# Sample attention, RWKV preparation and RWKV chunks in one block, and prompt attention outputs made turned

**Profile.** How to read it: one execution, slowest core, us unless ns; L and a number is a source line. 1 busy time by engine, 2 the same in 40 slices (tenths; PEclk the granted TensorE clock), 3 DMA queues, 4 the chain that set the end, 5 groups by cost and what they waited for, 6 DMA issues and landing times. The chain is left out here.

```text
span 809.2 us, 22494 instructions; the slowest of 8 cores (800.7 to 809.2 us)
## 1 busy us (share of the span) xinstructions
PE 755.0 (93%) x9588; PEld 685.2 (85%) x9588; DVE 416.0 (51%) x1120; ACT 289.3 (36%) x685; POOL 68.3 (8%) x99
## 2 busy tenths in 40 slices
PE   5999999999999885998899999999979899999995
PEld 4999999975666245986899999999969799999995
DVE  4696668451534155677454555555562314666302
ACT  5822121104343154322445454454322215444201
POOL 0014230000122000000111011101000000000000
PEclk9999999999899696999999999999989989999998
DMA  8524322306011122435300000000079638888862
GB/s 239 178 64 115 96 84 84 95 1 155 24 42 41 68 65 86 131 105 161 89 4 4 4 4 4 3 4 4 4 209 326 224 100 251 279 281 278 271 213 29
DMA packets 35147, 89.41 MB, mean 110 GB/s; under 512 B 5940, under 2 KB 15956, under 8 KB 34856
## 3 DMA queue, kind: packets, MB, share of 16 engines
q1 hardware_dynamic: 33384, 83.51, 34.1%
q0 software_dynamic: 1664, 4.46, 1.9%
HBM read 84.76 MB, written 3.20 MB: 109 GB/s over the span
## 5 line engine op out<-in xcount | busy, mean ns | idle before, releaser
L354 PE MATMUL psum<-h_high,pj_part 128*128 128x344 f32 (+1 forms) x704 | 165.2, 320 | 9.6 <-DVE pj_part L499 8.4
L354 PEld LDWEIGHTS psum<-h_high,pj_part 128*128 128x128 f32 x704 | 121.7, 191 | 11.2 <-issue 8.4
L354 PE MATMUL psum<-h_low,pj_part 128*128 128x344 f32 (+1 forms) x352 | 111.3, 316 | 0.0
L1587 PE MATMUL psum<-rc_W 64*64 64x64 f32 x1296 | 96.9, 219 | 2.0 <-issue 1.9
L1669 ACT ACTIVATE rc_W<-psum 128x256 f32<-128x256 f32 (+1 forms) x162 | 58.5, 361 | 97.1 <-PE psum L1587 95.9
L1587 PEld LDWEIGHTS psum<-rc_W 64*64 64x64 f32 x1296 | 83.4, 134 | 0.5 <-issue 0.5
L1578 PE MATMUL psum<-rc_W 64*64 64x128 f32 (+1 forms) x768 | 70.0, 266 | 0.4 <-issue 0.4
L354 PEld LDWEIGHTS psum<-h_low,pj_part 128*128 128x128 f32 x352 | 67.3, 191 | 0.6
L2263 PE MATMUL psum<-h,weights_late 128*128 128x138 f32 x512 | 61.2, 280 | 0.0
L2263 PEld LDWEIGHTS psum<-h,weights_late 128*128 128x128 f32 x512 | 60.7, 189 | 0.0
L404 ACT ACTIVATE pj_part<-pj_slot 128x1024 fp32r<-128x1024 f32 x19 | 20.1, 1060 | 83.0 <-PE psum L354 82.6
(11 more groups left out here) (399 smaller groups left out, 1596.7 us busy)
## 6 DMA issues: line engine op xcount, KB each, us to landing
weights_late<-in_w_post SPq DMA_DIRECT2D x63, 512.0 KB, 5.9
weights_early<-in_w_post SPq DMA_DIRECT2D x27, 512.0 KB, 5.9
pj_slot<-in_w_in SPq DMA_DIRECT2D x19, 512.0 KB, 4.1
mk_slot<-in_w_mkv SPq DMA_DIRECT2D x16, 512.0 KB, 3.9
rw<-in_x SPq DMA_DIRECT2D x4, 688.0 KB, 13.0
mp_uq<-in_w_uq SPq DMA_DIRECT2D x1, 1536.0 KB, 14.4
rw<-in_x SPq DMA_DIRECT2D x4, 344.0 KB, 8.4
rot<-in_rot SPq DMA_DIRECT2D x1, 1032.0 KB
```

The lines of the kernel that those rows point to most:

```text
L354: mm = pe.matmul(ps, part[:, j, a, kk * P:(kk + 1) * P], third((H, L)[b][:, kk, :], n)[:, cols], start=(kk == 0 and i == 0), stop=(kk == D ...
L1587: mm = pe.matmul(out(N_, h), W[h, p, NT_, :], W[h, p, N_, :], start=True, stop=True)
```

**Starting point.**

| | before |
|---|---|
| median of 3 runs | 810.9 us (810.55 to 905.18) |
| the profiled execution | 811.03 us |
| its span, slowest core (core 3) | 809.2 us |
| spans of the 8 cores | 800.7 to 809.2 us |
| TensorE (PE) busy | 755.0 us (93%) |
| VectorE (DVE) busy | 416.0 us (51%) |
| ScalarE (ACT) busy | 289.3 us (36%) |
| GpSimd (POOL) busy | 68.3 us (8%) |
| PE busy in 236 to 274 us (end of prompt attention) | 36.27 of 38 us, granted clock 0.91 |
| PE busy in 301 to 311 us (sample to preparation) | 0.42 of 10 us, granted clock 0.66 |
| PE busy in 390 to 591 us (chunks) | 194.05 of 201 us, granted clock 1.00 |

**Task.**

```python
# prompt attention, 8 heads, 64 values each
sc = (einsum('bqhd,bkhd->bhqk', qn, k_nope) + einsum('bqhr,bkr->bhqk', qr, k_rope)) * MLA_SCALE
pr = softmax(where(kpos <= qpos, sc, -inf))
o  = einsum('bhqk,bkhd->bqhd', pr, v)                      # (token, head, value)
# sample attention: the same against the paged latent cache, q absorbed by w_uk, o through w_uv
# RWKV preparation
decay = exp(-exp(-softplus(-(w0 + tanh(wd) @ w2)) - 0.5)); a = sigmoid(a0 + ad @ a2)
kk = heads(k * k_k); kk = kk / max(norm(kk), 1e-12);       k = k * (1 + (a - 1) * k_a)
# memory keys and values of the prompt
m = rmsnorm(mem, g); mem_k = m @ w_k; mem_v = m @ w_v
# RWKV recurrence, in chunks
S = S * d_t - (S kk_t)(kk_t * a_t) + v_t k_t;              out_t = S r_t
```

**Change tried.** Prompt attention: the outputs of two heads are made at a time, with the values as the stationary operand and 128 tokens moving, straight into the turned form (values on the partitions). One over the sum of each row is spread over the partitions by a product with the identity, copied by ScalarE and multiplied in by VectorE. The halo's outputs are made by head, 2 tokens each. The last transposes and the halo's mask and sum go. Then: the sample, preparation and chunk stages return their programs and run in one block, semaphores in place of the two barriers; all four decay scans are in the preparation; the warming products go; the memory values are taken out of PSUM after the first chunk's exponentials and factors.

```diff
-                def outputs(i):
-                    pe.wait_ge(S["ta_taken"], i + 1)
-                    pe.wait_ge(S["tb_taken"], i + 1)
-                    if i:
-                        pe.wait_ge(S["o_taken"], i)
-                    w = rows(i)
+                def pair_outputs(p):
+
+                    pe.wait_ge(S["ta_taken"], 2 * p + 2)
+                    pe.wait_ge(S["tb_taken"], 2 * p + 2)
+                    if p:
+                        pe.wait_ge(S["o_taken"], p)
                     for t in range(KT):
-                        vt = v[:, t, i * HD:(i + 1) * HD] if i < NH else v[:, t, :]
-                        mm = pe.matmul(B[6][0:w, 0:HD] if i < NH else B[6][0:w, :], pT[:, i % 2, t * w:(t + 1) * w], vt,
-                                       start=(t == 0), stop=(t == KT - 1))
+                        for e, h in enumerate(halves(P)):
+                            mm = pe.matmul(B[6][h, 0:OWN], v[:, t, (2 * p + e) * HD:(2 * p + e + 1) * HD], pT[:, e, t * P:(t + 1) * P],
+                                           start=(t == 0), stop=(t == KT - 1))
                     mm.then_inc(S["o_made"], 1)
+                    pe.wait_ge(S["r_done"], 2 * p + 2)
+                    for e, h in enumerate(halves(P)):
+                        mm = pe.matmul(B[6][h, OWN:2 * OWN], rinv[:, 2 * p + e:2 * p + e + 1].broadcast_to([P, HD]), k.mask("ident"),
+                                       start=True, stop=True)
+                    mm.then_inc(S["w_made"], 1)
+
+                def halo_outputs():
+                    pe.wait_ge(S["ta_taken"], HEADS)
+                    pe.wait_ge(S["tb_taken"], HEADS)
+                    pe.wait_ge(S["o_taken"], NH // 2)
+                    for i in range(0, NH, 2):
+                        for t in range(KT):
+                            for e, h in enumerate(halves(P)):
+                                q = HALO * (i + e)
+                                mm = pe.matmul(B[6][h, HALO * i // 2:HALO * (i // 2 + 1)], v[:, t, (i + e) * HD:(i + e + 1) * HD],
+                                               pT[:, NH % 2, t * RH + q:t * RH + q + HALO], start=(t == 0), stop=(t == KT - 1))
+                    mm.then_inc(S["o_made"], 1)
+                    pe.wait_ge(S["r_done"], HEADS)
+                    pe.matmul(B[6][:, OWN:OWN + RH], rinv[0:RH, NH:HEADS].broadcast_to([RH, P]), k.mask("ident", RH, RH),
+                              start=True, stop=True).then_inc(S["w_made"], 1)
...
-                    outputs(i)
+                    if i % 2:
+                        pair_outputs(i // 2)
                     if i in (1, 3):
                         keys(2 + i // 2, (1,))
-
-                pe.wait_ge(S["o_taken"], NH)
-                pe.wait_ge(S["k_taken"], 4 * NH // 2)
-                for i in range(4):
-                    mm = pe.transpose(B[7][:, i * P:(i + 1) * P], ot[:, i * P:(i + 1) * P], k.mask("ident"))
-                mm.then_inc(S["ot_made"], 1)
-
-                pe.wait_ge(S["hm2"], 1)
-                pe.wait_ge(S["e_done"], HEADS)
-                for i in range(4):
-                    mm = pe.matmul(B[0][:, i * HALO:(i + 1) * HALO], om[:, i * P:(i + 1) * P], k.mask("halo_sum", HALO, RH),
-                                   start=True, stop=True)
-                mm.then_inc(S["h_made"], 1)
+                halo_outputs()
...
             # VectorE, prompt attention
-                    dve.wait_ge(S["o_made"], i + 1)
-                    dve.wait_ge(S["r_done"], i + 1)
                     if i < NH:
-                        dve.tensor_scalar(ot[:, i * HD:(i + 1) * HD], B[6][:, 0:HD], rinv[:, i:i + 1], None, ALU.mult)\
-                           .then_inc(S["o_taken"], 1)
+                        if i % 2:
+                            dve.wait_ge(S["w_taken"], i // 2 + 1)
+                            dve.wait_ge(S["o_made"], i // 2 + 1)
+                            dve.tensor_tensor(k.mla[:, i // 2, HALO:HALO + OWN], B[6][:, 0:OWN], wide[:, :], ALU.mult).then_inc(S["o_taken"], 1)
...
             # VectorE, end of the sample stage
-                for q in range(DECAYED):
-                    decay(q)
...
         # preparation: TensorE
+            pe.wait_ge(before["low"], DK)
+            pe.wait_ge(before["mla_taken"], 2)
             keys(0)
...
         # preparation: ScalarE
+            act.wait_ge(before["uv_made"], 1)
             rounded(0)
             rounded(1)
...
         # preparation: VectorE
             rest(0)
             for q in range(G):
                 dve.tensor_scalar(kk[:, q, 0:T], rw[:, 4 + q, 0:T], k.vec("rw_k_k", q), None, ALU.mult)\
                    .then_inc(S["kk"], 1)
                 if q == 0:
                     rest(1)
+            decay(0)
+            decay(1)
             rest(2)
...
         # the chunk stage's block
             @block.tensor
             def _(pe):
+                sample_of[2](pe)
+                prep_of[2](pe)
                 pe.wait_ge(S["masks"], 16)
-                pe_warm(pe)
                 for p in range(4):
                     pe_products(pe, 0, p)
+                pe.wait_ge(before["v_taken"], 2)
+                pe.wait_ge(before["v_other"], 2)
...
             @block.scalar
             def _(act):
+                sample_of[3](act)
+                prep_of[3](act)
+                act.wait_ge(before["decayed"], 4)
+                act.wait_ge(before["b_made"], 4)
                 exponentials(act, 0)
+                prep_of[5](act)
                 exponentials(act, 1)
...
             @block.vector
             def _(dve):
+                sample_of[4](dve)
+                prep_of[4](dve)
                 dve.wait_ge(S["masks"], 16)
-                for KR in KR_:
-                    dve.tensor_copy(KR[:, :, ID, :], k.rm0[:, 3, :].unsqueeze(1).broadcast_to([P, 4, CH]))
+                turned = lambda KR: dve.tensor_copy(KR[:, :, ID, :], k.rm0[:, 3, :].unsqueeze(1).broadcast_to([P, 4, CH]))
+                dve.wait_ge(before["b_made"], 4)
+                turned(KR_[0])
+                turned(KR_[1])
                 dve_factors(dve, 0)
+                prep_of[6](dve)
+                turned(KR_[2])
```

More of the change, by code:

```diff
@@ new lines, in tensor, with gates, scores @@
+        def tensor(pe):
+            def gates(i):
+                q, n = divmod(i, 3)
+                if i == 0:
+                    pe.wait_ge(k.gates_in, 32)
+                    pe.wait_ge(S["tanh"], 1)
+                if i >= 2:
+                    pe.wait_ge(S["z_taken"], i - 1)
+                pe.matmul(B[i % 2][:, 0:C3], k.gates[0:HD, q * P:(q + 1) * P], third(rw[0:HD, 12, 0:T], n),
+                          start=True, stop=True).then_inc(S["z_made"], 1)
+                if i >= 2:
+                    pe.wait_ge(S["a_taken"], i - 1)
+                pe.matmul(B[2 + i % 2][:, 0:C3], k.gates[HD:P, q * P:(q + 1) * P], third(rw[HD:P, 12, 0:T], n),
+                          start=True, stop=True).then_inc(S["a_made"], 1)
+            def scores(kk):
+                for g in range(4):
+                    pe.matmul(SC[group(g), :], query(kk), k.turned_group(g, kk), start=(kk == 0), stop=False)
+            pe.wait_ge(k.turned_in, 16 * (NPG + 4))
+            scores(0)
+            gates(0)
+            gates(1)
+            scores(1)
+            gates(2)
+            for j in range(GP):
+                for g in range(4):
+                    mm = pe.matmul(SC[group(g), j * PAGE:(j + 1) * PAGE], rope_query(j), k.krT[:, g, :], start=False, stop=(j == GP - 1))
+            mm.then_inc(S["s_made"], 1)
+            pe.wait_ge(S["kr0"], 2)
+            for kk in range(KK):
+                pe.matmul(MISC[0:R, 0:TSEQ], query(kk), lat[:, kk, N0:T], start=(kk == 0), stop=False)
+            pe.matmul(MISC[0:R, 0:TSEQ], rope_query(0), kr0[:, :], start=False, stop=True)
+            for kk in range(KK):
+                mm = pe.transpose(MISC[0:TSEQ, TSEQ + kk * P:TSEQ + (kk + 1) * P], lat[:, kk, N0:T], ident)
+            mm.then_inc(S["nat_made"], 1)
+            gates(3)
+            pe.wait_ge(S["m_row"], 1)
+            pe.transpose(PT[0:1, MT:MT + P], col(MAX), ident).then_inc(S["mt_made"], 1)
+            gates(4)
+            pe.wait_ge(S["m_wide"], 1)
+            pe.matmul(PT[:, MB:MB + 1], m_wide[:, :, :].rearrange("p g r -> p (g r)"), k.mask("ones", 1, 1), start=True, stop=True)\
+              .then_inc(S["mb_made"], 1)
+            gates(5)
+            pe.wait_ge(S["e_done"], 2)
+            pe.wait_ge(S["m_bias"], 1)
+            pe.wait_ge(S["nk"], 1)
+            for j in range(GP):
+                pe.transpose(PT[:, j * P:(j + 1) * P], pr[:, j * PAGE:(j + 1) * PAGE], ident)
+            pe.transpose(MISC[0:TSEQ, PNT:PNT + R], pn[0:R, :], k.mask("ident", R, R)).then_inc(S["p_made"], 1)
+            gates(6)
+            gates(7)
+            pe.wait_ge(k.keys_in, 16 * NPG)
+            pe.wait_ge(S["p_taken"], 1)
+            for j in range(GP):
+                for g in range(4):
```

(251 more changed lines are left out.)

553 lines of the change are left out of this document (133 added, 420 removed).

**Forecast.** TensorE, busy 93% of the span, was taken to bound the kernel. Gains of 5 us (outputs by head), 7 (halo and tail), 4.5 net (sample to preparation) and 3.5 (preparation to chunks) sum to 20 us: 791 us, range 783 to 801.

**After the run.** Faster: a run takes 1.6% less time than it did.

The median went from 810.72 us to 797.48 us (795.95 to 798.23, 4 runs): a ratio of 0.984 (0.982 to 0.986), 13.2 us less, within 2% of the time before. The forecast was 791 us with a range of 783 to 801; it gave a gain of over 2% a chance of 0.66 and the outcome that came, within 2%, 0.32.

What follows compares the result with a forecast made beforehand.

Steps and rivals of the forecast that it cites:

- the merge: Sample, preparation and chunks in one block: 4.5 us net up to the preparation and 3.5 us up to the chunks gained.
- the prompt's part: Prompt attention: 5 us gained from outputs of two heads at a time, 7 us from the halo and tail.
- Sample to preparation: Between sample and preparation: without two decays and a barrier, TensorE's idle falls from 9.57 to about 3.5 us, 6 us gained.
- The decays in the preparation: Preparation: about 6 us of VectorE's decays return before the third rest and delay TensorE by 1 to 2 us.
- Preparation to chunks: Before the chunks: 2.42 us of idle and 4.53 us of warming become one wait near 3 us, 3.5 us gained.
- the feared clock: Chunks' start: without the warming products the clock falls to its lower level; part of the 800 us case.
- Paired outputs: Prompt attention, outputs by head: 1.95 us for two heads instead of 3.8; 5 us gained after the row sums' spread and turns.
- Halo and tail: End of prompt attention: ninth head's 9.97 us becomes 4.6 us, about 2 us of the tail goes; together 7 us gained.
- The other way that was named: VectorE and ScalarE bound paired heads, decays delay TensorE, clock falls at chunks: some 11 us gained, 800 us; within 2%, chance 0.32.
- the likeliest case: Whole kernel: all four places gain as forecast, 20 us in sum, 791 us; faster by over 2%, chance 0.66.

**Why the prediction was right in its range and too high in its gain.**

**The main cause of the measured 13.2 us.** TensorE bounds the kernel, and two waits of it at barriers and part of its work in prompt attention went. The merged block is worth about 8 us and prompt attention about 5: run alone, the merge made the spans of the undisturbed cores (mean granted clock above 0.95) 8.1 us shorter and the prompt's part 4.7 us, together 12.8, and the whole change 13.0. The forecast had 8 us for the merge and 12 for the prompt's part, 20 in all. The prompt's part was mis-sized by a factor of two or more, and this is why the outcome held likeliest, faster by over 2%, did not come. The merge's 8 us came out, but not all of its terms did, as the next three paragraphs show.

**Sample to preparation: right.** Forecast: TensorE's idle falls from 9.57 to about 3.5 us, 6 us won. Measured: 3.37 us of idle, and the stretch from the sample's first product to the preparation's fell from 32.1 to 25.9 us, 6.1 us. The wait left is one rounding by ScalarE and one rest by VectorE.

**The decays in the preparation: forecast 1 to 2 us, measured about 0.3.** VectorE's busy time in the preparation rose from 48.7 to 54.6 us on core 7, but TensorE's time from its first product there to the end of its last only from 68.28 to 68.59 us on the mean of the eight cores, and on core 7 not at all (68.96 to 68.77). VectorE had had idle time there that no one waited on.

**Preparation to chunks: right in the wait, and the feared clock came.** Forecast: 7 us of idle and unread warming products become a wait of 3 us, 3.5 us net won. Measured: 2.74 us of idle, and up to the chunks' first product 4.7 us won, the decays' 0.3 us already taken off. Then the clock fell on most cores: from first product to first level (the products on rc_W) 2.26 us before on every core, 3.55 us on the mean after, 1.3 us lost. That leaves 3.7 us for this place, near the forecast, but luck has a part in it: the 4.53 us that the forecast took for the warming hold at full clock alone. Four of the eight cores of the kernel before ran part of the warming at the lower level and took 6.03 to 6.23 us for it, 5.35 us on the mean, so 0.8 us more went with it than was forecast. The warming of core 5 of the kernel before, and the granted clock of this stretch (third figure from the end):

```profile
378.38 6.23 PE L1521 MATMUL psum<-masks 128*128 128x512 f32 x10 [2.42 <-PEq L1231]
378.38:384.61 6.23, 6.23 (x12) 2.43 (x14) 1.91 (x6) 2.80 (x6) 0.28 (x1) 0.73 0.88 239
```

Three rows of the whole change on core 4, which kept its clock at the chunks' start (third row) but not in prompt attention (the last pair of outputs and the halo):

```profile
255.09 2.99 PE L768 MATMUL psum<-turned,values 128*64 128x128 f32 x32 [2.42 <-issue]
...
259.80 4.63 PE L785 MATMUL psum<-turned,values 128*64 128x2 f32 x128 [0.36 <-issue]
...
362.96 0.65 PE L1538 MATMUL psum<-rc_KR,rc_BK 64*64 64x128 f32 x8 [2.74 <-DVE rc_BK L1708]
```

With five unread products put back in that wait the 2.26 us returned on every undisturbed core, but the products took 4.45 us where 2.74 us were idle, so nothing was won. In the wait, 1.30 us pass from the start of ScalarE's table load to its first exponential. The Trainium skill, "ScalarE: Activation LUTs", section "What ACT_TABLE_LOAD costs", gives 1283 ns for the load and 1380 ns more for a drain; the load agrees (1.28 us), and the drain does not show in this trace, where the exponential starts 0.02 us after the load's end. The measurement decides.

**Paired outputs: forecast 5 us, measured 2.0 us.** The price of a product record was right (62 ns against 60), and a pair of heads took 1.97 us. What was missing is that the outputs of head 6 had been TensorE's work while VectorE made the halo's mask and maximum, 2.5 us. With head 6's outputs moved behind head 7's turned probabilities, that cover is gone: the wait before the last outputs rose from 0.86 to 2.42 us. On the one core whose last pair kept full speed the stretch from head 0's transposes to the halo's products fell from 47.7 to 44.1 us, 3.6 us; on the mean of the cores it fell from 47.8 to 45.8 us, since after the idle the last pair took up to 3.68 us. With VectorE's copy put ahead of the halo's maximum the wait was 0.83 us, and with unread products in it there was none, and in both kernels the pair took 1.97 us on every undisturbed core. That shows the idle, not the form of the products, as the cause of the low clock in the last pair.

The Trainium skill, "TensorE: Matmul & The Clock Gate", section "What's actually happening", says that the array's clock is let through at half or in full, with half as the state of rest. The trace of core 7 agrees: the same 32 records took 1.97 us, and 3.68 us with a granted clock of 0.50, 1.87 times.

**Halo and tail: forecast 7 us, measured 3.9 us.** The step that failed took the 9.97 us of the slowest core as the halo's price. The weight loads of those products stood 0.85 us apart at first and 0.43 us apart later, so some 3 us of the 9.97 were low clock; on four of the eight cores the halo took 7.03 us, on the mean 8.16 us. The new halo was forecast at 4.6 us, from 36 ns a record. At full clock it takes 3.90 us, 30 ns a record, as one core showed with unread products in the idle ahead of the last pair; the 36 ns came from a group that mixes forms. In the whole change no core had its halo at full clock throughout: it took 4.63 to 6.99 us, 5.91 on the mean. So the halo gave 2.3 us, where 5.4 had been forecast, and would have given 3.1 at full clock; the tail gave 1.6 us (3.73 to 2.13 us), where 2 had been forecast.

**What the clock took of prompt attention.** With every part at full clock the stage would have gone from 58.5 us (four cores of the kernel before) to about 50.1 (an estimate, the sum of the 44.1, 3.90 and 2.13 us above), 8.4 us. The means were 59.7 and 53.8, so the lower clock cost 1.2 us before and 3.7 after. Of the 6.1 us that are missing from the forecast 12, some 2.5 are the clock's, and 3.6 were never there.

**The other way that was named** (VectorE bounds the paired heads, decays hold TensorE up, and the clock falls at the chunks: 800 us) was right in the clock at the chunks, wrong in the decays, and right about VectorE at one place only, the last pair; the time came out between it and the likeliest case.

**What to carry to other kernels.**

When work is joined into larger pieces on the bounding engine, ask what its old, smaller pieces used to cover: the paired products here cost what was forecast, and gave 3.6 us at full clock and 2.0 us on the mean core, not 5, because one of them had stood over another engine's 2.5 us of work. Read a duration on several cores before taking it as a price: where cores differ by the granted clock, part of it is not the instruction's. Waits at a barrier that the trace shows as idle time of the bounding engine were the more certain gain here (9.57 us became 3.37), and what remains after them is the real chain between the engines.

**What the runs showed of the hardware that was not expected.**

- A wait of 2.42 us on TensorE was followed by the lower clock on most cores, and not on all: the last pair of prompt outputs took 1.97 us on core 0, 2.99 us on core 4 and 3.68 us on core 7 of one execution, with the same wait ahead of it. With the wait filled or cut to 0.83 us it took 1.97 us on all eight undisturbed cores. One core's trace is no measure of the mean core.
- The 2.42 us of idle of the kernel before, ahead of the chunks' warming, was followed by products at full speed on four cores (4.53 us for ten records) and by a granted clock of 0.73 on core 5 (6.23 us). The 2.74 us without warming were followed by 0.65 to 1.12 us for the same eight records. After a wait of this length either can come.
- Products on 128*64 with 128 moving columns cost 62 ns a record in pairs on the two halves of the array, half of the 1.90 us / 16 = 119 ns of one on 128*128 with 64 moving columns. With only 2 moving columns a record still cost 3.90 us / 128 = 30 ns at full clock, and 6.99 us / 128 = 55 ns at the lower level.
